# A two-layer diffusion backbone on one core: two thirds of the first modulation move into the steps of the first input projection, and three transfer orders change

## The chip, the cores and the metric

The kernel runs on one core of one Trainium2 chip, in float32 throughout. The metric is the device time of one execution in microseconds (us). A core has a matrix engine (PE, TensorE), a vector engine (DVE), a scalar engine (ACT), a general engine (POOL, GpSimd) and a queue engine (SP). Transfers are issued by SP, ACT or POOL; those of SP travel in queue q1, those of ACT in q10 and those of POOL in q0 (a software queue).

## The reference, cut to what matters

```python
for i in range(DEPTH):                       # DEPTH = 2, D = 1024
    mod_l = (act_c @ w_mod[i] + b_mod[i]).reshape(bsz, 6, 1, d)
    sh1, sc1, ga1, sh2, sc2, ga2 = [mod_l[:, j] for j in range(6)]
    mod_c = (act_cc @ w_mod[i] + b_mod[i]).reshape(6, d)
    ...
    p_l = ada_norm(x, g_mix[i], sh1, sc1) @ w_in[i]
    p_c = ada_norm(xc, g_mix[i], csh1, csc1) @ w_in[i]
    ...                                      # attention A and B, scan C, w_out, experts
```

`w_mod[0]` is a 1024 x 6144 matrix, 24 MB. The input projection uses only the first 2048 of the 6144 results (shift and scale, sh1 and sc1). The other four vectors (ga1, sh2, sc2, ga2) are first used in the stage behind the scan. For the C columns of the projection each row is mixed with the rows before and behind it: `pf = p + mu * (0.5 * (prev + nxt) - p)`.

## The kernel before

The program is a row of stages with a barrier behind each: one modulation stage, and then for each layer input projection, attention, scan, mix output and experts.

The modulation stage (`modulation_phase`) loads all of `w_mod[0]` as eight transfers of 3 MB in four buffers. For each of them PE runs twelve 512-column matmuls with two columns of `act` as weights (one for latent, one for context tokens), into the 32-row strips of three PSUM banks. Twelve DVE adds then bring in the bias, each on two partitions, and twelve stores write `s_mod`.

The input projection (`input_projection_phase`) runs over steps i = -1 to 20. There are NT = 10 tiles of 128 tokens, of which CT = 2 are context. In steps 0 to 9 PE projects the C columns (1920, in four chunks of 480), in steps 10 to 19 the attention columns (1280, in three chunks). Work is spread over steps: tile i + 1 is normalised and transposed in step i, tile i - 2 is mixed and goes through the low-rank products, tile i - 3 is finished and stored. The buffer `pf` holds a tile's mixed rows: `load_prev` (SP) copies the rows above into it, POOL's transfers (L546, L549) add the rows below, and `mix` on DVE waits for them.

The names that the texts use:

- `load_x(i + 2)` (SP, L381) brings the next row block; ACT squares it (L630), DVE takes the mean (`scale_row`, L710), POOL the root, DVE normalises (`norm_row`, L716 and L719), PE transposes (`turn_rows`, L868).
- `mix` (DVE, L724 to L728) does the LOW part, 384 columns, which PE needs for `turn_low` (L877), and then the MAIN part. `key_norm` (L732 to L738), `bonus` (L767, L771) and `gates` (L744, L746) follow.
- `directions` (L752 to L761) finishes tile i - 3, POOL then forms `kd_sum` and `rr` (L560, L563), which `bonus` needs.
- POOL's last work on a tile in its step is a root for `key_norm` (`st`, L574).
- `store_gb` (SP, L439) waits for `bonus`. `load_prev` (SP, L416 and L418) stands behind it, and `load_x` behind that.
- `turn_queries` (PE, L913) waits for DVE's work on an attention tile (L781 to L806).

In layer 1 (`FUSE`) the x of a tile is first completed with two gathered rows of expert results (`add_experts`, DVE L690 to L699, gathers on POOL L526, gate vector `GA`).

## Time and profile before

| | |
|---|---|
| runs | 4614.45 us median of 3 (4609.21 to 4629.31) |
| profiled execution | 4620.16 us, span 4618.4 us |
| PE busy | 4027.0 us (87%) |
| DVE busy | 2166.9 us (47%) |
| ACT busy | 1234.9 us (27%) |
| POOL busy | 647.8 us (14%) |
| modulation stage | 0 to 77.4 us |
| input projection of layer 0 | 77.4 to 636.2 us |
| input projection of layer 1 | begins at 2396.9 us |

The profile is one execution, with times in us from the start of its span. A busy PE is not PE at its peak, since matmuls are pipelined. What matters for a stage is what the last engine to finish there waits for, which the timeline shows: behind each row stands how long its engine was idle and who ended that.

### The profile page before, as it was taken

To read this page: it belongs to the slowest core of one execution; us is meant where nothing else is said; L and a number is where in the kernel's file an instruction comes from. 1 tells how busy PE (TensorE), PEld (TensorE's weight loads), DVE (VectorE), ACT (ScalarE), POOL (GpSimd) and SP (SyncE) were. 2 spreads that over 40 slices of the span, in tenths; PEclk is the share of its full clock that TensorE was granted. 3 is DMA by queue.
4 is the path that set the end of the run, shared out by engine and by line. 5 is a ranking of instruction groups with operands and counts; after the bars stand their busy time and mean duration, and the time that the engine had idled before them with its cause. 6 is when DMAs were issued, how large, how long until landed. Compare 5 with 4: busy or idle time off the path is not lost. (4 is left out here: it accounts for less than half of the span.)

```text
span 4618.4 us, 87911 instructions
## 1 busy us (share of the span) xinstructions
PE 4027.0 (87%) x37506; PEld 2342.5 (51%) x37506; DVE 2166.9 (47%) x2932; ACT 1234.9 (27%) x2042; POOL 647.8 (14%) x634
## 2 busy tenths in 40 slices
PE   4998979989999795999968988799899979588995
PEld 1443545658888353444424444366688865333332
DVE  1465437766666553111115864377666655311113
ACT  0221126753433110000012211177443422000001
POOL 0232310013121100000002433200011100000001
PEclk7999979999999896999989999899999989699997
DMA  8567450115332664998977875510323233589997
GB/s 345 146 187 208 141 125 26 30 51 164 103 125 91 249 249 200 394 425 332 414 312 246 228 215 152 132 33 24 97 75 90 76 110 130 244 366 374 374 428 326
DMA packets 250754, 927.42 MB, mean 201 GB/s; under 512 B 36820, under 2 KB 100244, under 8 KB 221728
## 3 DMA queue, kind: packets, MB, share of 16 engines
q1 hardware_dynamic: 203928, 750.02, 43.7%
q0 software_dynamic: 28704, 117.20, 8.7%
q10 hardware_dynamic: 17768, 55.00, 3.0%
q8 instruction: 281, 4.60, 0.4%
q14 instruction: 73, 0.60, 0.0%
HBM read 717.07 MB, written 165.77 MB: 191 GB/s over the span
## 5 line engine op out<-in xcount | busy, mean ns | idle before, releaser
L855 PE MATMUL ps<-w,hT 128*128 128x480 f32 (+3 forms) x2240 | 871.9, 548 | 1.4 <-ACT hT L641 1.4
L2920 PE MATMUL ps<-w,xT 128*32 128x512 f32 (+2 forms) x3104 | 676.3, 621 | 75.7 <-DMA w<-in_e_w 70.5
L855 PEld LDWEIGHTS ps<-w,hT 128*128 128x128 f32 x2240 | 429.5, 196 | 422.8 <-issue 399.6
L2920 PEld LDWEIGHTS ps<-w,xT 128*32 128x32 f32 (+2 forms) x3104 | 240.8, 139 | 472.5 <-issue 463.4
L2812 DVE TENSOR_TENSOR sg<-sg,ps 128x512 f32<-128x512 f32 x46 | 31.6, 688 | 875.0 <-ACT sg L2557 875.0
L1169 DVE TENSOR_REDUCE nm<-ps 128x1 f32<-128x1280 f32 (+1 forms) x216 | 295.9, 1370 | 138.7 <-PE ps L1260 138.7
L2920 PE MATMUL ps<-w,hT 128*32 128x512 f32 (+2 forms) x1552 | 326.6, 599 | 3.7 <-ACT hT L2548 3.7
L1260 PE MATMUL ps<-KT,qs 32*128 32x512 f32 (+3 forms) x1200 | 283.1, 589 | 51.4 <-DMA ident<-in_k_ident 23.9
L1127 ACT ACTIVATE work<-ps,nm 128x1280 f32<-128x1280 f32 (+1 forms) x216 | 265.9, 1231 | 97.3 <-DVE nm L1169 93.1
L2268 PE MATMUL ps<-w_out,yT 128*128 128x512 f32 x576 | 258.7, 608 | 14.6 <-ACT yT L2108 14.6
L619 ACT ACTIVATE po<-ps 128x480 f32<-128x480 f32 (+3 forms) x140 | 75.1, 539 | 617.4 <-PE ps L855 615.3
L1857 PE MATMUL ps<-T,G 64*64 64x64 f32 x6400 | 210.8, 219 | 19.9 <-issue 17.4
L1273 PE MATMUL ps<-ident,work 128*128 128x128 f32 x1312 | 215.9, 292 | 5.7 <-ACT work L1134 4.3
L1134 ACT ACTIVATE work<-ps 128x512 f32<-128x512 f32 (+1 forms) x400 | 193.9, 518 | 87.0 <-PE ps L1273 85.5
L1273 PEld LDWEIGHTS ps<-ident,work 128*128 128x128 f32 x1312 | 141.2, 144 | 148.1 <-issue 73.1
L1857 PEld LDWEIGHTS ps<-T,G 64*64 64x64 f32 x6400 | 199.0, 135 | 25.6 <-issue 24.0
L2920 PEld LDWEIGHTS ps<-w,hT 128*32 128x32 f32 (+2 forms) x1552 | 114.8, 134 | 182.6 <-issue 175.8
L2268 PEld LDWEIGHTS ps<-w_out,yT 128*128 128x128 f32 x576 | 110.6, 195 | 151.9 <-issue 136.0
L1572 POOL TENSOR_TENSOR G<-G,mask 128x512 f32<-128x512 f32 x72 | 91.7, 1275 | 642.9 <-ACT G L1624 641.4
L2518 POOL DMA_INDIRECT xg<-s_f,idx x46 | 43.4, 942 | 978.5 <-PE ps L2908 892.3
L2548 ACT ACTIVATE hT<-ps 128x512 f32<-128x512 f32 x46 | 27.5, 597 | 549.4 <-PE ps L2914 540.9
L1260 PEld LDWEIGHTS ps<-KT,qs 32*128 32x128 f32 (+1 forms) x1200 | 97.6, 195 | 136.0 <-issue 76.0
(340 smaller groups left out, 5656.0 us busy)
## 6 DMA issues: line engine op xcount, KB each, us to landing
w<-in_e_w SPq DMA_DIRECT2D x192, 2048.0 KB, 20.4
wt<-in_w_mod SPq DMA_DIRECT2D x8, 3072.0 KB, 24.6
w_mod<-in_w_mod POOLq DMA_DIRECT2D x3, 8192.0 KB, 30.4
s_ye<-yo ACTq DMA_DIRECT2D x46, 512.0 KB, 10.7
w<-in_w_in SPq DMA_DIRECT2D x12, 1920.0 KB, 15.8
ra<-s_scan SPq DMA_DIRECT2D x160, 128.0 KB, 3.0
kb<-s_scan SPq DMA_DIRECT2D x160, 128.0 KB, 2.9
s_ye<-zero POOLq DMA_DIRECT2D x68, 256.0 KB, 4.6
```

The source lines that it names most:

```text
L619: taken = act.activation(po[i % 3][:, a:b], ps[:, c, a - c0:b - c0], ACT.Copy)
L855: mm = pe.matmul(ps[:, c, a - c0:b - c0], hT[i % 2][:, t, :], w[:, c, t, a - c0:b - c0], start=(t == 0), stop=(t == DT - 1))
L1127: act.activation(dst[:, 0:pt.keys], SCORE[n % 2][:, 0:pt.keys], ACT.Exp, bias=nm[:, m:m + 1], accum_out=sums[:, par, m:m + 1]).then_inc(ex ...
L1134: act.activation(dst[:, t * P:(t + n) * P], ps[:, bank, 0:n * P], ACT.Copy).then_inc(pT_done, 1)
L1169: dve.tensor_reduce(nm[:, m:m + 1], SCORE[n % 2][:, 0:pt.keys], AX.X, ALU.max, negate=True).then_inc(max_done, 1)
L1260: mm = pe.matmul(SCORE[n % 2][:, k0:k0 + w], qs[par][at, q, :], KT[at, kb, k0:k0 + w], start=True, stop=True)
L1273: tr = pe.transpose(ps[:, bank, t * P:(t + 1) * P], src[:, (t0 + t) * P:(t0 + t + 1) * P], ident[:])
L1572: pool.tensor_tensor(reads, reads, mask[:, z, 0:C].unsqueeze(1).broadcast_to([P, CH, C]), ALU.mult).then_inc(masked, 1)
L1857: mm = pe.matmul(bank(j)[half[z], h, :], G[par][half[z], j, z, h, C:P], T[half[z], j, h, :], start=True, stop=True)
L2268: mm = pe.matmul(ps[:, PB(t) + c, :], yT[:, q, :], w[:, q, c * 512:(c + 1) * 512], start=(q == 0), stop=(q == DT - 1))
L2518: pool.indirect_dma_start(xg[b][:], None, net.f, bass.IndirectOffsetOnAxis(idx[:, k:k + 1], 0)).then_inc(x_in[b], 16)
L2920: mm = pe.matmul(ps[lo:hi, bank, :], xs[:, t, lo:hi], w[p % 3][:, t, cols], start=(t == 0), stop=(t == nt - 1), skip_group_check=len(tiles ...
```

## The change

The modulation stage now computes only the first third of `w_mod[0]` (2048 columns), as eight transfers of 1 MB in eight buffers, four matmuls each, one DVE add over 128 partitions and four stores.

The other two thirds are sixteen pieces of 1 MB, in steps 1 to 16 of the layer 0 projection. Piece i - 1 belongs to step i. POOL loads it (`load_piece`) at the end of step i - 1, into the one buffer `w_mod`. PE multiplies it (`modulate`) between the first and the second chunk of its step, into PSUM bank 7. DVE adds bank 7 to `res` (`add_piece`) between `norm_row` and `mix`. Behind pieces 7 and 15 POOL stores the third (`store_mod`) and waits until it has landed; behind the first of these it loads the next bias.

Three orders change beside that. In steps 9 and later of both layers SP does `store_gb` and `load_prev` ahead of `store_rv`, and DVE does `bonus` ahead of `mix`. At the opening of layer 1 SP waits for the first gathered rows before it loads `w`, and the load of the second x is issued by ACT. In the scan, the first wait for two memsets stands later.

```diff
 def modulation_phase(nc, net, ps):
...
-        wt = [sb(f"wt{b}", [P, 6 * D]) for b in range(WB)]
+        wt = [sb(f"wt{n}", [P, THIRD]) for n in range(DT)]
...
 # input_projection_phase, SP
+                if FUSE:
+                    sp.wait_ge(y_in, 32)
                 for c in sorted(range(len(C_CHUNKS)), key=lambda c: not runs(0, c)):
                     load_w(C_CHUNKS[c][0], c, ATT, C_CHUNKS[c][1])
...
                 for i in range(-1, LAST + 2):
+                    ends = i >= NT - 1
...
                         load_attn_w(1)
+                    if ends and is_tile(i - 3):
+                        store_gb(i - 3)
+                    if ends and is_tile(i - 1):
+                        load_prev(i - 1)
                     if is_tile(i - 2):
                         store_rv(i - 2)
...
-                    if is_tile(i - 3):
+                    if not ends and is_tile(i - 3):
                         store_gb(i - 3)
-                    if is_tile(i - 1):
+                    if not ends and is_tile(i - 1):
                         load_prev(i - 1)
-                    if i + 2 < NT:
+                    if i + 2 < NT and not (FUSE and i == -1):
                         load_x(i + 2)
...
 # POOL
+                def load_piece(n):
+                    if n > 0:
+                        pool.wait_ge(wm_used, n)
...
+                    pool.dma_start(w_mod[:], src).then_inc(wm_in, 16)
...
+                def store_mod(g):
+                    pool.wait_ge(mod_added, DT * (g + 1))
+                    for c in range(MOD_C):
+                        at = (1 + g) * THIRD + c * MOD_N
+                        pool.dma_start(net.mod[0][:, at:at + MOD_N], res[strip(c), :]).then_inc(mod_stored, 16)
+                    pool.wait_ge(mod_stored, 16 * MOD_C * (g + 1))
...
+                if PIECES:
+                    pool.memset(res[:], 0.0).then_inc(res_clear, 1)
+                    pool.wait_ge(res_clear, 1)
+                    load_bias(0)
+                    load_piece(0)
...
                 for i in range(-1, LAST + 1):
                     step(i)
+                    n = piece_of(i)
+                    if n is not None:
+                        if n + 1 < PIECES:
+                            load_piece(n + 1)
+                        if n % DT == DT - 1:
+                            store_mod(n // DT)
+                            if n + 1 < PIECES:
+                                load_bias(n // DT + 1)
...
 # ACT
                 for i in range(-1, LAST + 1):
                     step(i)
+                    if FUSE and i == -1:
+                        act.wait_ge(x_used, 1)
+                        act.wait_ge(x_st, 16)
+                        act.dma_start(x[:], stream_rows(net, layer, *segment(1))).then_inc(x_in, 16)
...
 # DVE
+                def add_piece(n):
+                    if n % DT == 0:
+                        dve.wait_ge(res_in, 16 * MOD_C * (n // DT + 1))
+                    dve.wait_ge(wm_used, n + 1)
+                    dve.drain()
+                    dve.tensor_tensor(res[:], res[:], ps[:, 7, :], ALU.add).then_inc(mod_added, 1)
...
                         norm_row(i)
+                    if piece_of(i) is not None:
+                        add_piece(piece_of(i))
...
+                    ends = i >= NT - 1
+                    if ends and is_tile(i - 3):
+                        bonus(i - 3)
                     if is_tile(i - 2):
                         mix(i - 2, LOW, low_done)
...
 # PE
+                def modulate(i):
...
+                    pe.wait_ge(wm_in, 16 * (n + 1))
+                    if i >= 3:
+                        pe.wait_ge(w_added, min(i - 2, NT))
+                    if n > 0:
+                        pe.wait_ge(mod_added, n)
+                    for c in range(MOD_C):
+                        mm = pe.matmul(ps[strip(c), 7, :], net.act[:, n % DT, :], w_mod[:, c * MOD_N:(c + 1) * MOD_N],
+                                       start=True, stop=True)
+                    mm.then_inc(wm_used, 1)
...
                     project(i, 0)
+                    modulate(i)
                     project(i, 1)
```

On PE, a middle step of the layer 0 projection stood so before, from one `turn_rows` (L868) to the next:

```order
L868 MATMUL ps<-ident,h 128x128 x8
L877 MATMUL ps<-ident,pf_1 128x128 x3
L855 MATMUL ps<-w,hT_1 128x480 x8
L888 MATMUL ps<-w_1,lt 128x512 x2
L896 MATMUL ps<-a_1,lt 128x512 x2
L855 MATMUL ps<-w,hT_1 128x480 x8
L901 MATMUL ps<-g_1,lt 128x512
L855 MATMUL ps<-w,hT_1 128x480 x16
L868 MATMUL ps<-ident,h 128x128 x8
```

The same step on PE with the change (line numbers are those of the changed kernel):

```order
L936 MATMUL ps<-ident,h 128x128 x8
L945 MATMUL ps<-ident,pf_1 128x128 x3
L923 MATMUL ps<-w,hT_1 128x480 x8
L958 MATMUL ps<-w_1,lt 128x512 x2
L966 MATMUL ps<-a_1,lt 128x512 x2
L923 MATMUL ps<-w,hT_1 128x480 x8
L971 MATMUL ps<-g_1,lt 128x512
L923 MATMUL ps<-w,hT_1 128x480 x8
L998 MATMUL ps<-w_mod,act 2x512 x4
L923 MATMUL ps<-w,hT_1 128x480 x8
L936 MATMUL ps<-ident,h 128x128 x8
```

The four matmuls of a piece (L998) now stand between the first and the second chunk of the next tile.

On SP, step 9 of layer 0 stood so before, from the attention weights on (L433 and L434 are `store_rv`, L439 is `store_gb`, L416 and L418 are `load_prev`):

```order
L393 DMA w<-in_w_in 128x8x480 x2
L433 DMA s_scan<-pf_1 128x512
L434 DMA s_scan<-pf_1 128x512
L393 DMA w<-in_w_in 128x8x320
L439 DMA s_gb<-gb 128x1024
L416 DMA pf_1<-po_1 1x16x120
L418 DMA pf_1<-po_1 112x1920
L418 DMA pf_1<-po_1 15x1920
```

The same place on SP with the change:

```order
L401 DMA w<-in_w_in 128x8x480 x2
L449 DMA s_gb<-gb 128x1024
L426 DMA pf_1<-po_1 1x16x120
L428 DMA pf_1<-po_1 112x1920
L428 DMA pf_1<-po_1 15x1920
L443 DMA s_scan<-pf_1 128x512
L444 DMA s_scan<-pf_1 128x512
L401 DMA w<-in_w_in 128x8x320
```

The four transfers of `store_gb` and `load_prev` have moved ahead of the two that wait for the mixed rows.

On POOL, the end of step 8 and the beginning of step 9 with the change (before, the row `L574 TENSOR_TENSOR st<-st,minus_half 128x8` was followed at once by the three transfers that add the rows below):

```order
L615 TENSOR_TENSOR st<-st,minus_half 128x8
L559 DMA w_mod<-in_w_mod 128x2048
L571 DMA s_mod<-res 2x512 x4
L564 DMA res<-in_b_mod 2x512 x4
L587 DMA pf_1<-po_1 112x1920
L587 DMA pf_1<-po_1 15x1920
L590 DMA pf_1<-po_1 1x16x120
```

A piece, four stores with a wait for their landing, and four loads of the bias have come between.

## Rows read from the trace of the kernel before

**Rows 1.** Timeline of the modulation stage: start, us, engine, line, operation [idle before <- releaser].

```profile
11.66 4.09 PE L258 MATMUL ps<-wt,act 128*2 128x512 f32 x24 [11.66 <-DMA wt<-in_w_mod]
...
63.77 2.76 PE L258 MATMUL ps<-wt,act 128*2 128x512 f32 x24 [1.99 <-DMA wt<-in_w_mod]
...
66.67 8.58 DVE L249 TENSOR_TENSOR res<-ps,bias 2x512 f32<-2x512 f32 x12 [63.42 <-PE ps L258]
...
77.36 0.36 SPq L381 DMA_DIRECT2D x<-in_ctx  x1
```

**Rows 2.** Timeline of one middle step of the layer 0 projection.

```profile
227.11 1.62 DVE L724 SCALAR_TENSOR_TENSOR pf<-pf,po 128x384 f32<-128x384 f32 x1
...
239.65 0.69 DVE L771 TENSOR_TENSOR gb<-pf,st 128x512 f32<-128x512 f32 x1
...
241.65 1.66 POOL L574 TENSOR_TENSOR st<-st,minus_half 128x8 f32<-128x8 f32 x1
...
243.04 2.19 SPq L381 DMA_DIRECT2D x<-in_x  x1
...
249.87 1.06 ACT L630 ACTIVATE h<-x 128x1024 f32<-128x1024 f32 x1 [2.73 <-DMA x<-in_x]
...
258.93 1.62 DVE L724 SCALAR_TENSOR_TENSOR pf<-pf,po 128x384 f32<-128x384 f32 x1
...
261.88 0.33 PE L877 MATMUL ps<-ident,pf 128*128 128x128 f32 x1 [1.68 <-DVE pf L728]
```

**Rows 3.** Engines in one step of the layer 0 projection: busy us (instructions), granted clock, DMA share, GB/s.

```profile
230.40:262.30 31.90, 30.23 (x88) 14.32 (x87) 22.60 (x25) 8.51 (x14) 11.92 (x9) 1.00 0.65 185
```

**Rows 4.** DMA issues of the whole program: KB each, median us from issue to landing.

```profile
w_mod<-in_w_mod POOLq DMA_DIRECT2D x3, 8192.0 KB, 30.4
```

**Rows 5.** Timeline of steps 9 to 11 of layer 0 (SP, POOL, ACT and DVE on the mixed rows).

```profile
375.46 1.74 POOL L546 DMA_DIRECT2D pf<-po  x2 [4.95 <-DMA pf<-po]
...
389.47 0.56 DVE L724 SCALAR_TENSOR_TENSOR pf<-pf,po 128x384 f32<-128x384 f32 x1 [13.69 <-DMA pf<-po]
...
409.55 0.57 ACT L619 ACTIVATE po<-ps 128x480 f32<-128x480 f32 x1 [1.98 <-PE ps L855]
...
413.53 1.74 POOL L546 DMA_DIRECT2D pf<-po  x2 [8.91 <-DMA pf<-po]
...
423.95 0.56 DVE L724 SCALAR_TENSOR_TENSOR pf<-pf,po 128x384 f32<-128x384 f32 x1 [13.56 <-DMA pf<-po]
...
437.43 1.66 POOL L574 TENSOR_TENSOR st<-st,minus_half 128x8 f32<-128x8 f32 x1
...
445.65 1.74 POOL L546 DMA_DIRECT2D pf<-po  x2 [6.56 <-DMA pf<-po]
...
455.99 0.56 DVE L724 SCALAR_TENSOR_TENSOR pf<-pf,po 128x384 f32<-128x384 f32 x1 [11.62 <-DMA pf<-in_k_zero]
```

**Rows 6.** Timeline of one attention step of the layer 0 projection.

```profile
495.15 17.35 PE L855 MATMUL ps<-w,hT 128*128 128x480 f32 x48
...
503.00 0.56 DVE L806 TENSOR_TENSOR po<-po,G 128x384 f32<-128x384 f32 x1
...
513.11 17.35 PE L855 MATMUL ps<-w,hT 128*128 128x480 f32 x48
```

**Rows 7.** Timeline of the opening of the layer 1 projection.

```profile
2410.03 0.75 DVE L690 TENSOR_SCALAR ya<-ya,gate 128x1024 f32<-128x1024 f32 x1 [34.20 <-DMA yb<-s_ye,row]
...
2443.56 1.97 PE L868 MATMUL ps<-ident,h 128*128 128x128 f32 x8 [11.52 <-DVE h L719]
...
2456.02 1.23 DVE L696 TENSOR_TENSOR ya<-ya,GA 128x1024 f32<-128x1024 f32 x1 [6.12 <-DMA GA<-s_mod]
```

**Rows 8.** Timeline of PE in steps 10 and 11 of layer 1.

```profile
2757.36 0.90 PE L877 MATMUL ps<-ident,pf 128*128 128x128 f32 x3 [7.87 <-DVE pf L728]
...
2790.06 0.90 PE L877 MATMUL ps<-ident,pf 128*128 128x128 f32 x3 [10.98 <-DVE pf L728]
```

**Rows 9.** Timeline of the first instructions of the layer 0 scan.

```profile
1009.19 0.52 POOL L1546 MEMSET state<- 128x512 f32 x1
```

More of the change, by code:

```diff
@@ L205, in modulation_phase @@
         act = net.act
-        wt = [sb(f"wt{b}", [P, 6 * D]) for b in range(WB)]
-        bias = sb("bias", [P, NBK, NW])
-        res = sb("res", [P, NBK, NW])
-        cond_in, sig_done, act_done, b_in = sem("cond_in"), sem("sig_done"), sem("act_done"), sem("b_in")
-        w_in = [sem(f"w_in{b}") for b in range(WB)]
-        w_used, added, stored = (sem(n) for n in ("w_used", "added", "stored"))
-        chunk = lambda t, c: t[32 * (c % QC):32 * (c % QC) + 2, c // QC, :]
-        def store(eng, first):
-            for c in range(first, NCH, 2):
-                eng.wait_ge(added, c + 1)
-                eng.dma_start(net.mod[0][:, c * NW:(c + 1) * NW], chunk(res, c)).then_inc(stored, 16)
+        wt = [sb(f"wt{n}", [P, THIRD]) for n in range(DT)]
+        bias = sb("bias", [P, MOD_N])
+        res = sb("res", [P, MOD_N])
+        cond_in, sig_done, act_done, b_clear, b_in = (
+            sem(n) for n in ("cond_in", "sig_done", "act_done", "b_clear", "b_in"))
+        w_in = [sem(f"w_in{n}") for n in range(DT)]
+        summed, added, stored = (sem(n) for n in ("summed", "added", "stored"))
         with nc.Block() as block:
@@ L234, in _ @@
                 act_e.activation(sig[:], cond[:], ACT.Sigmoid).then_inc(sig_done, 1)
-                for c in range(NCH):
-                    src = ins["b_mod"][0][c * NW:(c + 1) * NW].partition_broadcast(2)
-                    act_e.dma_start(chunk(bias, c), src).then_inc(b_in, 16)
-                store(act_e, 1)
-                act_e.wait_ge(stored, NCH * 16)
+                act_e.wait_ge(b_clear, 1)
+                for c in range(MOD_C):
+                    src = ins["b_mod"][0][c * MOD_N:(c + 1) * MOD_N].partition_broadcast(2)
+                    act_e.dma_start(bias[strip(c), :], src).then_inc(b_in, 16)
+                act_e.wait_ge(added, 1)
+                for c in range(1, MOD_C, 2):
+                    act_e.dma_start(net.mod[0][:, c * MOD_N:(c + 1) * MOD_N], res[strip(c), :]).then_inc(stored, 16)
             @block.vector
             def _(dve):
+                dve.memset(bias[:], 0.0).then_inc(b_clear, 1)
+                dve.memset(ps[:, 0, :], 0.0).then_inc(b_clear, 1)
                 dve.wait_ge(sig_done, 1)
                 dve.tensor_tensor(act[:].rearrange("p t j -> p j t"), cond[:], sig[:], ALU.mult).then_inc(act_done, 1)
-                dve.wait_ge(b_in, NCH * 16)
-                dve.wait_ge(w_used, DT)
-                for c in range(NCH):
-                    q = slice(32 * (c % QC), 32 * (c % QC) + 2)
-                    dve.tensor_tensor(chunk(res, c), ps[q, c // QC, :], chunk(bias, c), ALU.add).then_inc(added, 1)
+                dve.wait_ge(b_in, MOD_C * 16)
+                dve.wait_ge(summed, 1)
+                dve.tensor_tensor(res[:], ps[:, 0, :], bias[:], ALU.add).then_inc(added, 1)
             @block.tensor
@@ L345, in input_projection_phase @@
         A, B = slice(0, A_Q + A_KV), slice(A_Q + A_KV + V_W - B_V, QK_W + V_W - B_V)
+        PIECES = (6 * D // THIRD - 1) * DT if layer == 0 else 0
+        if PIECES:
+            w_mod, res = sb("w_mod", [P, THIRD]), sb("res", [P, MOD_N])
+        wm_in, wm_used, res_clear, bank_clear, res_in, mod_added, mod_stored = (
+            sem(n) for n in ("wm_in", "wm_used", "res_clear", "bank_clear", "res_in", "mod_added", "mod_stored"))
+        piece_of = lambda i: i - 1 if 0 <= i - 1 < PIECES else None
         is_tile = lambda j: 0 <= j < NT
@@ L705, in _ @@
                     dve.wait_ge(no_r, CT)
+                if PIECES:
+                    dve.memset(ps[:, 7, :], 0.0).then_inc(bank_clear, 1)
+                def add_piece(n):
[4 more added lines that the diff above has]
+                    dve.tensor_tensor(res[:], res[:], ps[:, 7, :], ALU.add).then_inc(mod_added, 1)
                 def scale_row(i):
@@ L823, in _ @@
                         key_norm(i - 2)
-                    if is_tile(i - 3):
+                    if not ends and is_tile(i - 3):
                         bonus(i - 3)
@@ L885, in lora @@
                         pe.wait_ge(w_added, j)
+                    if piece_of(i) is not None:
+                        pe.wait_ge(mod_added, piece_of(i) + 1)
                     for z in range(NZ):
@@ L1816, in end @@
                     def end(j):
+                        if i == 0 and j == 0:
+                            pe.wait_ge(ones_set, 2)
                         for z in range(NZ):
```

45 lines of the change are left out of this document (28 added, 17 removed).

## The prediction, written before the changed kernel was run

> **What bounds the kernel now.** I read the timeline of the first 80 us, then PE's timeline through both input projections, and wherever PE waits, all engines in that place. The page's own chain covers only the last experts, which the change doesn't touch.
>
> The modulation stage is a pure transfer stage. PE works on the first 3 MB at 11.66 and on the eighth at 63.77 [rows 1], so 21 MB take 52.1 us, 2.48 us per MB, and the first byte seems to move at 11.66 - 3 x 2.48 = 4.2 us. Behind the last load come 2.76 us of PE, 8.58 us of twelve small DVE adds and the stores, and the next stage begins at 77.36.
>
> In the projection's middle steps, `mix` starts at 227.11 and again at 258.93 [rows 2]: 31.8 us per step. PE is busy for 30.2 of 31.9 us [rows 3] and waits 1.68 us for `mix` [rows 2], so it isn't PE that sets the step, but a ring: `mix` to `bonus` on DVE (13.2 us, to 240.3), then SP gets to `load_prev` and behind it to the load of x (243.04), x lands and ACT squares it at 249.87, DVE does `directions` and `norm_row` and starts the next `mix` at 258.93. Whatever delays x or lies on DVE before `mix` lengthens each step.
>
> **The change part by part**, against the profiled execution (4620.16 us; the median of the runs is 5.7 us below it).
>
> *Modulation stage.* 8 MB end at 4.2 + 8 x 2.48 = 24.0. Four of the twelve matmuls are 2.76 / 3 = 0.9 us, one DVE add reads 512 PSUM columns (8.58 / 12 = 0.7 us; it is over 128 partitions, but a partition more costs no time), two stores per queue and their landing take 77.36 - 75.25 = 2.1 us plus about 0.9 us for issuing. End at about 28.9: **-48.4 us** (bounds -50 and -44; the latter if a 1 MB transfer with 8 KB runs has the rate of the row below).
>
> *Opening of layer 0.* Piece 0 shares the transfer engines with the weights, ahead of the second x, which PE waits for: 1 MB, **+2.5**.
>
> *Steps 1 and 2.* PE isn't kept waiting there: two times four matmuls, **+1.9** (0.9 each; at the pace of the first twelve, 4.09 us, 1.4 [rows 1]).
>
> *Middle steps, six rings (i = 2 to 8).* DVE's `add_piece` lies before `mix`, 0.7 us and a gap of 0.1: +0.8. PE's piece is done by then, as it comes behind the first chunk, and PE has its 1.7 us wait to take in its 0.9. The transfer is what costs. POOL issues it behind its root at 241.65 + 1.66 = 243.3 [rows 2], the very moment at which SP issues x (243.04) and ACT waits for it until 249.87. If the queues share the engines, x is late by up to the time of the whole piece: 2.5 us at the modulation stage's rate; 3.8 us at 30.4 / 8 per MB, the row of the same matrix in POOL's queue [rows 4]. If POOL's queue gets nothing until x is in, it is 0. I take 2.3, near the first, since the piece has started but isn't done when x lands. Ring +3.1, six times: **+18.6** (bounds 6 x 0.8 = 5 and 6 x 4.6 = 28).
>
> The Trainium skill ("DMA: Bandwidth & Descriptors", section Queues, rings and completion order) says that each DMA engine goes round between the queues for which it has work, a packet at a time. By that rule x is late by most of the piece, which speaks against the change; a queue served in order of issue would give a sum some 14 us lower.
>
> *Step 8 to 9.* POOL now issues piece 8, four stores, waits for them behind that piece, and issues four bias loads, before the transfers for `pf` that stood at 375.46 [rows 5]. With 0.9 us per issue (1.74 for two) and a piece on its way until about 378 they go at about 382.5, 7 us later and into the loads of the attention weights, which SP sends in this step. `mix` of tile 7 (389.47) is late by 5.5, and I add 1.5 for what then collides behind it: **+7** (bounds 2 and 10). `bonus`, `load_prev` and everything in this tail move along.
>
> *Tail, layer 0, steps 10 and 11.* `load_prev` of tile 8 goes some 10 us earlier, but POOL's transfers for tile 8 wait then for tile 9's last chunk, copied by 409.55 + 0.57 = 410.1, where they stood at 413.53 [rows 5]: 3.4 us. For tile 9 `load_prev` no longer waits for `mix` of tile 8; POOL's transfers for tile 9 then stand behind its root only, 437.43 + 1.66 = 439.1, less 3.4, less 1.45 for `bonus` that is no longer in between: 434.2 where they stood at 445.65. They land in 10.3 us as before (445.65 to 455.99), at about 444.5; `bonus` of tile 8 ends at about 445, so `mix` of tile 9 starts there and not at 455.99: 11 us, and its `gates` have one `bonus` less ahead: **-12.4** (bounds -3.4, if only the first wait moves, and -14). The piece of that step in front of POOL's transfers: **+1**.
>
> *Attention steps 12 to 16.* PE has no gap there (495.15 to 513.11, 17.95 us, of which 17.35 are chunks and the rest transposes, [rows 6]): 5 x 0.95 = **+4.8**. DVE now waits with a tile's query work for `modulate`, some 8 us into the step; its work took until 503.56, 8.5 us from the step's start, so it ends at 16.5 of then 18.9 us: hidden with 2 us to spare. If a piece lands too late, PE waits; upper bound 5 x 2 us more.
>
> *Layer 1 opening.* With `w` held back, the first gathered rows have only about 2.5 MB beside them, and come 2 to 4.5 us before 2410.03 [rows 7]. The second x no longer stands behind the weights, and PE doesn't wait 11.5 us at 2443.56 but perhaps 5. But the next tile is bound by `GA` (DVE waits for it until 2456.02), behind some 3 MB of constants on SP, which comes earlier only by what left that queue. I take **-6.5** (bounds 0 and -11).
>
> *Layer 1 tail.* The same as in layer 0, without pieces: PE's waits of 7.87 and 10.98 us [rows 8] shrink by 3.5 and by 8.5: **-12** (bounds -3.5 and -14.5).
>
> *Scan.* PE and DVE waited for a 0.52 us memset [rows 9], twice: **-1.3**.
>
> Sum: -48.4 + 2.5 + 1.9 + 18.6 + 7 - 12.4 + 1 + 4.8 - 6.5 - 12 - 1.3 = -44.8. The profiled execution would be 4575, the median of runs 4569.7: I say **4570**.
>
> **The rivals.**
>
> A. *The pieces cost x nothing* (x late by 0, POOL's stores hardly in the way). For it: the DMA share in a step is only 0.65 [rows 3]. Against: at the moment of issue the engines are busy. 13.8 + 4 us less: 4552. Chance 0.15.
>
> B. *The pieces cost more*: 3.8 us per ring, and 2 us of PE waiting in each of five attention steps. 9 + 10 us more: 4589. The row of 30.4 us speaks for it [rows 4]; that it is from another stage with other traffic, against. Chance 0.16.
>
> C. *The reorderings give almost nothing*, since the transfers that were moved ahead collide with the attention weights and with POOL's: only 3.5 us in each tail and 0 at the opening. 9 + 8.5 + 6.5 = 24 us more: 4594. For it: `load_prev` of tile 8 would be issued right behind 3.8 MB of weights. Chance 0.10.
>
> D. *Slower than before*: the piece isn't there when `modulate` asks for it. It has from 243.3 to about 252.8, 9.5 us, before it stops PE, and 1.7 us more are taken in by PE's wait. Since `modulate` stands in PE's order ahead of `turn_rows`, and DVE's `mix` waits for it too, each us beyond is a us per step, sixteen times. 44.8 / 16 = 2.8 us: it decides from a landing 14 us after the issue. At 18 us, it is +64 us on the sum: 4634, and more from there on. POOL's `pf` transfers took 14 us to `mix` (375.46 to 389.47, [rows 5]) under the attention weights, but no middle step has such traffic. Chance 0.05.
>
> The forecast as it stands has 0.54.
>
> **The numbers.** The forecast's own range is 4558 to 4582. The range 4550 to 4596 takes in A, B and most of C, and leaves out D and the far ends. A change of 0.5% (23 us) is about what a measurement can tell from none. Faster by more than that (below 4591): the forecast, A, more than half of B and a third of C, 0.82. Within it: the rest of B and C and a part of D, 0.14. Slower: D, 0.04.
>
> **What would show it.** In the profile of the changed kernel the projection begins at 29 instead of 77.4. In the middle steps `mix` recurs every 35 us, ACT waits longer for x at its square (L630 before), and PE's wait for `mix` grows to about 4 us; if the period stays at 32.6, A holds. At step 9 POOL's transfers for `pf` go out 7 us later relative to the step. From `mix` of tile 7 to `mix` of tile 9 it was 66.5 us (389.47 to 455.99); with the change it is about 55 in layer 0, and in layer 1 shorter by some 11 as well. If it is not, C holds. In steps 12 to 16 PE's step is 18.9 us. A PE wait with the new piece's load as releaser would be D's sign, and wrong for the forecast. It would be wrong too if the first stage's load ran slower by 8 KB runs, or if stages that I took as untouched moved.

## The result and the profile after

| | before | after |
|---|---|---|
| runs, median | 4620.02 us of 10 (4609.21 to 4634.41) | 4602.78 us of 10 (4591.99 to 4611.74) |
| ratio | | 0.9958, 95% interval 0.9947 to 0.9969 |
| profiled execution | 4620.16 us | 4607.37 us (span 4605.4) |

The change gains 0.42%, some 17 us where 45 were forecast. The stages, from both profiles (each begins with its first POOL instruction, the layer 1 projection with its first memset behind two gathers; in the last column before was profiled a second time):

| stage, us | before | after | difference | forecast | before again |
|---|---|---|---|---|---|
| modulation | 77.4 | 29.5 | -47.9 | -48.4 | 79.7 |
| projection 0 | 559.3 | 591.4 | +32.1 | +23.4 | 563.3 |
| attention 0 | 372.4 | 376.5 | +4.1 | 0 | 374.7 |
| scan and mix output 0 | 752.1 | 749.7 | -2.4 | -1.3 | 750.3 |
| experts 0 | 638.6 | 638.6 | 0 | 0 | 638.1 |
| projection 1 | 568.5 | 564.9 | -3.6 | -18.5 | 571.2 |
| attention 1 | 327.9 | 331.3 | +3.4 | 0 | 330.5 |
| the rest | 1322.2 | 1323.6 | +1.4 | 0 | 1317.4 |

The modulation stage is nearly as forecast. Timeline of the changed kernel, its last load, add and stores, and the next stage's first load (it answers to [rows 1]):

```profile
24.03 1.89 PE L260 MATMUL ps<-wt,act 128*2 128x512 f32 x8 [1.42 <-DMA wt<-in_w_mod]
...
26.06 0.69 DVE L251 TENSOR_TENSOR res<-ps,bias 128x512 f32<-128x512 f32 x1 [22.42 <-PE ps L260]
26.78 0.59 SPq L228 DMA_DIRECT2D s_mod<-res  x2
29.46 0.36 SPq L389 DMA_DIRECT2D x<-in_ctx  x1
```

A middle step in the changed kernel (it answers to [rows 2]): the adds of a piece (L768) and `mix` (L787) recur after 35.8 us, x is issued at 240.14, the piece at 240.40, and ACT has x at 250.95. PE takes up this piece at 250.79.

```profile
224.38 0.69 DVE L768 TENSOR_TENSOR res<-res,ps 128x512 f32<-128x512 f32 x1
224.99 0.85 DVE L787 SCALAR_TENSOR_TENSOR pf<-pf,po 128x384 f32<-128x384 f32 x1
...
238.78 1.66 POOL L615 TENSOR_TENSOR st<-st,minus_half 128x8 f32<-128x8 f32 x1
...
240.14 2.13 SPq L389 DMA_DIRECT2D x<-in_x  x1
240.40 0.64 POOL L559 DMA_DIRECT2D w_mod<-in_w_mod  x1
...
250.79 1.04 PE L998 MATMUL ps<-w_mod,act 128*2 128x512 f32 x8 [0.78 <-issue]
250.95 1.06 ACT L679 ACTIVATE h<-x 128x1024 f32<-128x1024 f32 x1 [6.69 <-DMA x<-in_x]
...
260.79 0.85 DVE L787 SCALAR_TENSOR_TENSOR pf<-pf,po 128x384 f32<-128x384 f32 x1
```

From x's issue to ACT it is 10.8 us, where it was 6.8: 4.0 us late, at about the same DMA share over the step (0.62, where it was 0.65). Engines in that step (us, busy us and instructions of PE, PEld, DVE, ACT, POOL; granted clock, DMA share, GB/s; it answers to [rows 3]):

```profile
227.16:262.96 35.80, 31.61 (x93) 14.26 (x94) 22.44 (x26) 8.47 (x14) 12.62 (x10) 1.00 0.62 195
```

Steps 8 and 9 in the changed kernel (they answer to the first row of [rows 5]). POOL waits 6.91 us for its stores to land, the transfers for the mixed rows go at 359.52, DVE's add waits 12.99 us for the bias, and `mix` of tile 7 starts at 372.39. Counted from `turn_low` of the step before (334.63; 357.24 before), the transfers go 6.7 us later and `mix` starts 5.5 us later, as forecast:

```profile
357.48 2.05 POOL L564 DMA_DIRECT2D res<-in_b_mod  x4 [6.91 <-DMA s_mod<-res]
359.52 1.78 POOL L587 DMA_DIRECT2D pf<-po  x2
...
366.15 0.69 DVE L768 TENSOR_TENSOR res<-res,ps 128x512 f32<-128x512 f32 x1 [12.99 <-DMA res<-in_b_mod]
...
372.39 0.56 DVE L787 SCALAR_TENSOR_TENSOR pf<-pf,po 128x384 f32<-128x384 f32 x1 [4.19 <-DMA pf<-po]
```

Tile 8 there, POOL's transfers and `mix` (13.6 us apart, where it was 10.4 in [rows 5]):

```profile
392.97 1.70 POOL L587 DMA_DIRECT2D pf<-po  x2 [6.50 <-ACT po L668]
...
406.60 0.56 DVE L787 SCALAR_TENSOR_TENSOR pf<-pf,po 128x384 f32<-128x384 f32 x1 [4.08 <-DMA pf<-po]
```

Attention steps with a piece in the changed kernel (they answer to [rows 6]): from one group of query transposes to the next 19.12 us, where it was 17.95; the piece is ready each time.

```profile
474.15 0.93 PE L983 MATMUL ps<-ident,po 128*128 128x128 f32 x7
474.91 6.61 PE L923 MATMUL ps<-w,hT 128*128 128x480 f32 x16
481.45 1.04 PE L998 MATMUL ps<-w_mod,act 128*2 128x512 f32 x8
482.42 11.01 PE L923 MATMUL ps<-w,hT 128*128 128x480 f32 x32
493.27 0.93 PE L983 MATMUL ps<-ident,po 128*128 128x128 f32 x7
```

The opening of layer 1 in the changed kernel (it answers to [rows 7]). The second row transposes stand 16.1 us behind the first (22.2 before), with a wait of 4.94 us where it was 11.52. The third wait 9.07 us, since DVE waits 15.92 us for `GA`. PE's step behind that wait (2453.5 to 2474) runs at a granted clock of 0.90, the same step of before at 1.00:

```profile
2382.72 0.34 SPq L389 DMA_DIRECT2D x<-s_x  x1
...
2406.05 1.94 PE L936 MATMUL ps<-ident,h 128*128 128x128 f32 x8 [30.34 <-DVE h L782]
...
2422.13 1.97 PE L936 MATMUL ps<-ident,h 128*128 128x128 f32 x8 [4.94 <-DVE h L782]
...
2433.16 0.51 SPq L395 DMA_DIRECT2D GA<-s_mod  x1
...
2444.29 1.23 DVE L749 TENSOR_TENSOR ya<-ya,GA 128x1024 f32<-128x1024 f32 x1 [15.92 <-DMA GA<-s_mod]
...
2453.50 1.97 PE L936 MATMUL ps<-ident,h 128*128 128x128 f32 x8 [9.07 <-DVE h L782]
```

Engines in that step, in the changed kernel and then before (columns as above):

```profile
2453.50:2474.00 20.50, 20.50 (x52) 10.57 (x53) 4.64 (x5) 3.37 (x6) 3.32 (x4) 0.90 0.50 144
```

```profile
2466.70:2487.20 20.50, 20.50 (x53) 9.74 (x52) 4.85 (x6) 3.71 (x7) 5.41 (x6) 1.00 0.66 166
```

Its tail, PE's waits (they answer to [rows 8]; 7.87 has grown to 9.60, 10.98 has shrunk to 5.00), and POOL's transfers for tile 8 with the `mix` that waits for them:

```profile
2730.69 1.72 POOL L587 DMA_DIRECT2D pf<-po  x2 [6.54 <-ACT po L668]
...
2740.23 6.30 SPq L428 DMA_DIRECT2D pf<-po  x2
...
2745.78 0.56 DVE L787 SCALAR_TENSOR_TENSOR pf<-pf,po 128x384 f32<-128x384 f32 x1 [8.42 <-DMA pf<-po]
...
2747.66 0.90 PE L945 MATMUL ps<-ident,pf 128*128 128x128 f32 x3 [9.60 <-DVE pf L791]
...
2772.26 0.90 PE L945 MATMUL ps<-ident,pf 128*128 128x128 f32 x3 [5.00 <-DVE pf L791]
```

### The profile page after: what moved, and what is told of

Its sections match the earlier page's. It is cut to its first block and busy times, and to the rows that moved or that the text cites. A ratio compares the mean times of both kernels' runs of the same rounds, so it can differ in the third digit from the quotient of the medians.

```text
span 4605.4 us, 87982 instructions
## 1 busy us (share of the span) xinstructions
PE 4031.4 (88%) x37506; PEld 2339.4 (51%) x37506; DVE 2170.1 (47%) x2940; ACT 1235.0 (27%) x2042; POOL 669.9 (15%) x667
## 5 line engine op out<-in xcount | busy, mean ns | idle before, releaser
L3006 PE MATMUL ps<-w,xT 128*32 128x512 f32 (+2 forms) x3104 | 674.4, 619 | 73.8 <-DMA w<-in_e_w 68.7
L2898 DVE TENSOR_TENSOR sg<-sg,ps 128x512 f32<-128x512 f32 x46 | 31.6, 687 | 871.0 <-ACT sg L2643 871.0
L1213 ACT ACTIVATE work<-ps,nm 128x1280 f32<-128x1280 f32 (+1 forms) x216 | 265.9, 1231 | 98.3 <-DVE nm L1255 94.2
L1943 PE MATMUL ps<-T,G 64*64 64x64 f32 x6400 | 210.1, 219 | 20.4 <-issue 17.8
```

The lines of the kernel that those rows point to most:

```text
L1213: act.activation(dst[:, 0:pt.keys], SCORE[n % 2][:, 0:pt.keys], ACT.Exp, bias=nm[:, m:m + 1], accum_out=sums[:, par, m:m + 1]).then_inc(ex ...
L1943: mm = pe.matmul(bank(j)[half[z], h, :], G[par][half[z], j, z, h, C:P], T[half[z], j, h, :], start=True, stop=True)
L3006: mm = pe.matmul(ps[lo:hi, bank, :], xs[:, t, lo:hi], w[p % 3][:, t, cols], start=(t == 0), stop=(t == nt - 1), skip_group_check=len(tiles ...
```

## The experiments

The theory: x is late because the piece's bytes share the transfer engines with it, in proportion to their number (S). The rivals: POOL's issue or the piece's own work on PE and DVE cost the time (T); the opening and the tails don't give what was forecast. "Ring" is the distance of PE's `turn_low` in the middle steps, in us, one number per step. A time with its range is the median of 4 executions (10 for both tails as before, 5 for the better versions), one without is that of a single execution.

**The piece at another moment.** POOL issues it in the middle of the step, behind its product `rr`.

```diff
                         pool.tensor_tensor(rr[:], rr[:], kd_sum[:], ALU.mult).then_inc(rks_done, 1)
+                    if quiet(i):                       # steps 3 to 12
+                        load_piece(piece_of(i) + 1)
```

> POOL issues each piece's load behind its product rr of the same step (in steps 3 to 12), some 17 us later than x, when the DMA rows show the engines nearly idle, and not behind its root at the moment at which SP issues x. All bytes, all matmuls and all adds stay. Theory (the collision with x costs the steps): the middle step falls from 35.9 us to about 32.7, five to six steps, and the layer 0 projection from 591 us to about 574; the kernel is 17 us faster than with the change, about 4586. Rival (the pieces cost by being on DVE, PE and POOL at all): the step stays above 35 and the time stays at 4603.

Measured: 4571.25 us (4563.23 to 4576.30), ratio 0.9885 (0.9866 to 0.9904): 31 us better than the change, where 17 were expected. In the profiles the layer 0 projection takes 564.6 us where it took 591.4: 19 of the 27 us are in the six rings, 6 in step 8 to 9, whose piece moved too. The ring went from 33.6, 36.1, 35.8, 35.5, 36.2 to 31.1, 31.1, 31.6, 32.1, 32.2, and ACT had x 6.7 to 7.5 us after its issue:

```profile
199.72 2.13 SPq L389 DMA_DIRECT2D x<-in_x  x1
...
207.22 1.06 ACT L683 ACTIVATE h<-x 128x1024 f32<-128x1024 f32 x1 [1.45 <-DMA x<-in_x]
...
217.43 0.64 POOL L559 DMA_DIRECT2D w_mod<-in_w_mod  x1
```

The work of a piece is all still there, so T's second half falls: the five rings take 31.6 us on average, as before (31.6).

**More and fewer bytes.** An additional 0.5 MB behind each piece, and pieces of an eighth and of half the bytes, in the same place.

```diff
                     pool.dma_start(w_mod[:], src).then_inc(wm_in, 16)
+                    if n > 0:
+                        pool.wait_ge(twin_in, 16 * n)
+                    pool.dma_start(twin[:], src[:, 0:THIRD // 2]).then_inc(twin_in, 16)
```

> The changed kernel, with half of each piece loaded a second time into a buffer that nobody reads, right behind the piece. The extra 0.5 MB is moved at the same moment. Theory (x waits for the bytes that POOL's queue has put beside it): the middle step grows by 1.2 us (0.5 MB at 2.5 us per MB) from 35.9 to about 37, if the queues share until the piece is in. Rival (x is not late by the bytes): the step stays at 35.9.

```diff
-                    pool.dma_start(w_mod[:], src).then_inc(wm_in, 16)
+                    pool.dma_start(w_mod[:, 0:THIRD // 8], src[:, 0:THIRD // 8]).then_inc(wm_in, 16)
```

> The changed kernel with pieces of an eighth of the bytes: each load brings 256 of the 2048 columns (128 KB), all instructions, waits and places as they are (so two thirds of the modulation vectors are computed from a buffer that is otherwise zero). Theory S, the transfer engines are shared and x is late by the piece's own bytes: 2.5 us per MB and some, so x is late by 0.5 us instead of 4.0, the ring recurs at 31.1 to 32.0 us instead of 35.8, and the layer 0 projection takes about 565 us instead of 591. Rival T, it is POOL's issue or the adds and matmuls of a piece, not its bytes: the ring stays at 35 to 36 us and the projection at 588 to 592.

> The changed kernel with pieces of half the bytes (1024 of the 2048 columns, 512 KB), all else as it is (two thirds of the modulation vectors are computed from a half zero buffer). Theory S, lateness in proportion to bytes: x late by 2.0 us, the ring at 33.5 to 34 us, the layer 0 projection about 577. Rival T, a fixed cost of a transfer in POOL's queue: 35 to 36 us and 588 to 592, as with whole pieces.

Measured in the layer 0 projection (the two small ones send other tokens to the experts, since their vectors differ, so that their later stages and whole times, 5436 and 5448 us, don't compare; with 0.5 MB more the whole is 4600.67 us):

| bytes behind x | x's issue to ACT, five steps | mean | ring, from the second step on |
|---|---|---|---|
| none (before) | 6.7, 6.8, 6.9, 6.3, 7.3 | 6.8 | 30.7, 31.8, 31.9, 31.2, 32.2 |
| 128 KB | 7.8, 7.6, 7.2, 7.8, 7.5 | 7.6 | 31.1, 31.6, 32.2, 32.8, 32.4 |
| 0.5 MB | 9.7, 10.4, 8.7, 10.6, 11.8 | 10.2 | 32.1, 35.4, 33.7, 35.6, 36.7 |
| 1 MB (the change) | 11.2, 11.1, 10.8, 10.5, 11.3 | 11.0 | 33.6, 36.1, 35.8, 35.5, 36.2 |
| 1.5 MB | 11.1, 12.6, 11.1, 11.1, 11.6 | 11.5 | 33.6, 37.5, 36.1, 36.0, 36.6 |

An issue in POOL's queue with few bytes costs at most 0.8 us: T falls. But S's proportion falls too: 0.5 MB, just the size of x, makes it late by 3.4 us, 1 MB by 4.2, and 1.5 MB by only 0.5 more (the ring's mean went from 35.4 to 36.0 us, where 37 was expected). Timeline of the kernel with pieces of half the bytes, x's issue and ACT's square:

```profile
272.08 2.15 SPq L389 DMA_DIRECT2D x<-in_x  x1
...
282.68 1.06 ACT L680 ACTIVATE h<-x 128x1024 f32<-128x1024 f32 x1 [6.45 <-DMA x<-in_x]
```

The same of the kernel with 0.5 MB more behind each piece; three times the bytes, 0.4 us more:

```profile
278.87 2.25 SPq L390 DMA_DIRECT2D x<-in_x  x1
...
289.93 1.06 ACT L683 ACTIVATE h<-x 128x1024 f32<-128x1024 f32 x1 [6.93 <-DMA x<-in_x]
```

Beyond 1 MB the bytes hardly count, and the landings show why. In the changed kernel the piece issued at 240.40 lands 10.3 us later, at 250.7, just ahead of ACT's start at 250.95. So the whole piece, twice the size of x, was through before ACT had x. With 0.5 MB more behind it, the piece lands at 289.7, again just ahead of ACT (289.93), and the additional load 2.6 us behind it. DMA of the changed kernel between 240 and 251.5 (packets, MB, rate; share of each queue; the piece's issue to landing):

```profile
DMA packets 623, 3.35 MB, mean 291 GB/s; under 512 B 77, under 2 KB 77, under 8 KB 495
q1 hardware_dynamic: 430, 1.92, 52.8%
q0 software_dynamic: 193, 1.42, 46.4%
w_mod<-in_w_mod POOLq DMA_DIRECT2D x1, 1024.0 KB, 10.3
```

At this rate 1 MB takes 3.6 us, an estimate that comes near the 4.2 us; the prediction had taken 2.48 us per MB from the modulation stage. The Trainium skill ("DMA: Bandwidth & Descriptors", section Queues, rings and completion order) has each DMA engine go round between the queues, a packet at a time. The trace agrees in that both queues move data side by side, and the prediction's "most of the piece" holds. That 0.5 MB cost 1.8 to 4.5 us, step against step, and mostly more than the 1.8 that it takes at the same rate, isn't explained.

**The piece in x's own queue.** Same bytes for pieces 1 to 7, on SP behind x, issued 2.2 us after x where POOL issued them 0.3 us after it.

```diff
+                        if piece_of(i) is not None:    # SP, behind load_x(i + 2)
+                            sp.wait_ge(wm_used, i)
+                            sp.dma_start(w_mod[:], src).then_inc(wm_sp, 16)
...
-                        if n + 1 < PIECES:
+                        if n + 1 < PIECES and i + 2 >= NT:
                             load_piece(n + 1)
```

> The changed kernel with pieces 1 to 7 issued by SP, right behind the load of x of the same step, instead of by POOL at that moment: same bytes, same work, nearly the same time of issue, another queue. Theory S, with the queues sharing the engines and one queue being served in order: x is through first, ACT's square stands 7 to 7.5 us behind x's issue (10.8 in the changed kernel), the ring recurs at 31.1 to 32 us, the layer 0 projection takes 565 to 568 us and the whole kernel about 24 us less than the changed one, ratio to before 0.989 to 0.991. Rival V, the bytes delay x whatever the queue: the ring stays at 35 to 36 us and the ratio at 0.996. Rival W, the piece on SP delays SP's own next transfers (the issue of 1 MB and what queues behind it): ring between, 33 to 35.

Measured: 4565.74 us (4562.44 to 4567.63), ratio 0.9880 (0.9864 to 0.9897). ACT has x 6.1 to 6.5 us after its issue, and the ring is 31.1 in all six steps. The kernel is 37 us better than the change, where 24 were expected. The layer 0 projection gives 22.8 of the 41 us between the two profiles; the rest lies in stages that this edit doesn't touch, and isn't explained (the granted clock over the whole span is 0.932 here and 0.926 in the change):

```profile
231.09 2.20 SPq L390 DMA_DIRECT2D x<-in_x  x1
233.33 0.42 SPq L514 DMA_DIRECT2D w_mod<-in_w_mod  x1
...
237.23 1.06 ACT L684 ACTIVATE h<-x 128x1024 f32<-128x1024 f32 x1
```

PE is now the bound there; one such step, with the columns as above:

```profile
220.06:251.16 31.10, 31.10 (x95) 14.32 (x94) 22.18 (x26) 8.51 (x15) 11.96 (x9) 1.00 0.73 224
```

V and W fall: it isn't the bytes alone. In x's queue the piece goes behind x and costs it nothing; in POOL's queue it cost nothing when it came 17 us later. What a piece in POOL's queue costs if it is issued 2 us later than in the change wasn't tried, so the queue and those 2 us aren't fully parted.

**Both tails as before.**

```diff
-                    ends = i >= NT - 1                 # SP, DVE
+                    ends = False
```

> The changed kernel with both tails in the order of before. Theory after the trace: the tail order is worth 4 us in layer 0, where PE with the pieces bounds it, and 8 in layer 1; undone, the layer 0 projection takes 595 us and that of layer 1 575, the kernel 4615. Rival (the prediction): 12 us each, 603 and 579.

Measured: 4613.62 us (4607.03 to 4620.36), ratio 0.9986 (0.9974 to 0.9998), so the tails are worth 11 us in the medians. In the profiles the layer 0 projection takes 603.1 (591.4) and the layer 1 projection 572.5 (564.9): 11.7 and 7.6, where 4 and 8 were expected. Counted from `turn_low` of step 9 to the first queries, and so without what varies ahead of the tail, the order is worth 9.9 us in layer 0 and 8.8 in layer 1. In layer 1 PE's waits are those of before again:

```profile
2754.61 0.90 PE L945 MATMUL ps<-ident,pf 128*128 128x128 f32 x3 [8.23 <-DVE pf L791]
...
2787.80 0.91 PE L945 MATMUL ps<-ident,pf 128*128 128x128 f32 x3 [11.48 <-DVE pf L791]
```

**Layer 1's opening as before**, and then three changes of it: no wait for the gathered rows; the third tile's gate vector, x, gain and shift on ACT behind its copies; the same as early as their buffers are free.

```diff
-                if FUSE:                               # SP
-                    sp.wait_ge(y_in, 32)
...
-                    if FUSE and i == -1:               # ACT: the load of the second x
...
-                    if i + 2 < NT and not (FUSE and i == -1):
+                    if i + 2 < NT:
```

> The changed kernel with the opening of the second layer as before: no wait for the gathered rows ahead of w, second x issued by SP. Theory after the trace: the opening as changed loses about 4 us until the third tile (PE stands 9 us for the gate vector and is at its lower clock after it), so undoing it gains 2 to 5 us in the stage, and the layer 1 projection takes 563 us where it takes 567. Rival (the prediction's step): undoing it costs 6 us, 573.

> The changed kernel without SP's wait for the gathered rows ahead of the weights of the layer 1 projection; the second x is still issued by ACT. Counted from SP's first load of the stage, PE's third row transposes stood at 69.0 us before, 70.8 with the change, 68.2 with the opening as before. Theory G, the gate vector for the third tile stands on SP behind the weights and the constants, and holding the weights back makes it later by 7 us just as the second x comes 7 us earlier: without the wait the second tile keeps its gain and the gate vector is issued about 7 us sooner, so the third transposes stand at 62 to 64 us and the projection takes 5 to 7 us less than the changed one (558 to 560 us). Rival H, without the wait the second x collides with the weights and nothing is gained: second transposes at 44 to 46 us, third at 68 to 70.

> The changed kernel with its wait, but the third tile's gate vector, x, gain and shift are issued by ACT as soon as their buffers are free, instead of by SP behind the weights and the constants. Theory G: SP's place is what makes the third tile late; third row transposes at 62 to 64 us from the stage's first load (70.8 with the change), right behind PE's 20.5 us on the second tile's step, and the projection 5 to 7 us shorter than the changed one. Rival I, the constants and weights still in flight delay these loads wherever they are issued: third transposes at 68 us or later.

```diff
                             act.dma_start(rows(net.x, (i + 1) * P), x[:]).then_inc(x_st, 16)
+                        if FUSE and i == 0:
+                            act.dma_start(GA[:], net.mod[layer - 1][0][5 * D:6 * D].partition_broadcast(P)).then_inc(ga_in, 16)
+                            act.wait_ge(x_used, 2)
+                            act.wait_ge(x_st, 32)
+                            act.dma_start(x[:], stream_rows(net, layer, *segment(2))).then_inc(x_in, 16)
```

> The changed kernel, with the third tile's gate vector and x of layer 1 issued by ACT right behind its square of the second tile (in the run before they stood behind ACT's copies of the second chunk, 22 us later), and gain and shift right behind the transposed rows. Theory G, the third tile is late because its gate vector is issued late: it then lands before DVE asks for it (DVE waited 14.9 to 15.9 us for it), and PE's third row transposes stand at 62 to 63 us from the stage's first load instead of 69.2 (issued later by ACT) and 70.8 (by SP), right behind the 20.5 us of PE's step; the layer 1 projection takes 555 to 560 us. Rival I, the constants and the weights in flight delay it at any place: third transposes at 67 us or later.

| | PE's second, third row transposes, us from the stage's first load | issue of `GA` for the third tile, from there | first `turn_low`, from the stage's start | layer 1 projection |
|---|---|---|---|---|
| before (two profiles) | 46.7, 68.9 and 46.2, 68.7 | 50.3 and 49.7 | 93.6 and 93.3 | 568.5 and 571.2 |
| the change | 39.4, 70.8 | 50.4 | 97.4 | 564.9 |
| opening as before | 45.7, 68.2 | 49.4 | 92.9 | 563.8 |
| no wait for the rows | 39.7, 68.8 | 48.0 | 94.8 | 560.6 |
| gate vector on ACT, late | 39.6, 69.2 | 55.8 | 96.6 | 560.7 |
| gate vector on ACT, early | 39.4, 62.0 | 34.1 | 86.6 | 554.3 |

The opening as before was timed: 4591.76 us (4589.88 to 4604.17), ratio 0.9934 (0.9918 to 0.9951), if anything better than with the new one. The last three took 4590.19, 4587.11 and 4579.37 us, one execution each. The second tile does come 6 to 7 us earlier, as forecast, and all of it is lost at the third. Taking the wait away or moving the loads to ACT behind its copies brought little, so that theory G looked wrong; but on ACT behind its copies the gate vector was issued even later, at 2428.61. Issued at 2406.94 it is there when DVE asks, DVE doesn't wait for it at 2420.26, and PE runs on from its step without a wait. The other three loads moved with it, so their shares aren't parted. Timeline of that kernel:

```profile
2406.94 0.45 ACTq L683 DMA_DIRECT2D GA<-s_mod  x1
...
2420.26 1.23 DVE L758 TENSOR_TENSOR ya<-ya,GA 128x1024 f32<-128x1024 f32 x1
...
2434.80 1.09 PE L945 MATMUL ps<-ident,h 128*128 128x128 f32 x8
```

**Both thirds stored at the end.**

```diff
-                        pool.dma_start(res[strip(c), :], ins["b_mod"]...
+                        pool.dma_start(res[strip(c), g, :], ins["b_mod"]...
...
-                        if n % DT == DT - 1:
-                            store_mod(n // DT)
+                        if n == PIECES - 1:
+                            store_mod(0)
+                            store_mod(1)
```

> The changed kernel with a result buffer for each third, both biases loaded at the opening and both thirds stored behind the last piece, so that POOL has no four stores, no wait for them and no bias loads between piece 8 and its transfers for the mixed rows of tile 7. Theory 'POOL is held there': in the changed kernel POOL waited 6.9 us for the stores and 2 us each went into issuing, and step 8 to 9 of PE took 39.6 us; without it that step takes 34 to 36 us, and PE's first transposes of queries come 4 to 6 us earlier in the layer 0 projection. Rival 'the attention weights and piece 8 make the step long': it stays at 38.5 us or more.

Measured: step 8 to 9 takes 34.6 us, where it was 39.6, so POOL was held by its stores. But the projection takes 591.1, 0.3 less: it lost 2.2 us up to the first `turn_low` (99.1 for 96.9), where POOL now loads both biases, and 2.4 in the six rings. Kernels with the changed kernel's own layer 0 projection have 96.9 to 98.8, 207.7 to 209.1 (210.7 here) and 37.0 to 39.7 there, so of the 5 us up to 2.7 can be chance. Why the rings are longer isn't settled.

**Before, once more.**

> The kernel before, unchanged, profiled a second time. Question: are the attention stages really longer in the changed kernels (layer 0: 375 to 379 us against 372.4 in the one profile of before; layer 1: 330 to 332.5 against 327.9), though no instruction of them was changed? Theory 'noise of one profile': this second profile of before has 375 to 378 and 330 to 332 us. Rival 'the change costs something there': it has again 372.4 and 327.9 within 0.5 us. The middle ring should recur at 31.8 us and the layer 1 projection take 568 to 569 us by both.

Its numbers are the last column of the first table. Stages that the change doesn't touch differ by 0.5 to 5 us between two profiles of one kernel, as much as between before and after. That the attention stages are mostly longer in the changed kernels (372.8 to 378.7 and 328.8 to 334.1, against 372.4 to 374.7 and 327.9 to 330.5 before) may be an effect of 1 to 3 us; it stays open.

**A better version.** Pieces 1 to 7 on SP behind x, pieces 8 to 12 on POOL in mid-step, the early gate vector; then the same with both thirds stored at the end.

> Three edits on the changed kernel: pieces 1 to 7 on SP behind the load of x; pieces 8 to 12 on POOL but behind its product rr in the middle of the step instead of at its end; layer 1's gate vector, x, gain and shift early on ACT. From the parts: 4566 (pieces on SP alone) less 3 for steps 8 to 10 of layer 0, less 6 for the opening of layer 1: 4557, ratio to before 0.985 to 0.988. If the parts don't add, it stays at 0.988.

> The same as the kernel with pieces on SP and the early gate vector, and in addition a result buffer for each third with both stored at the end, so that POOL isn't held by stores in step 8. Theory 'POOL is held there': 2 to 4 us less than that kernel, ratio 0.9845 to 0.987. Rival, the gain is given back in the next steps, as with the store alone (step 8 to 9 was 5 us shorter there and the projection only 0.3 us): the same ratio within 0.0005.

Measured: 4551.83 us (4547.14 to 4558.08), ratio 0.9848 (0.9829 to 0.9866), the best of all, 51 us better than the change (4557 was expected); with the late store 4560.74 (4544.82 to 4562.85), 0.9859 (0.9837 to 0.9880), no better. The projections take 557.6 and 554.9 us in the first of them, so the parts add: 33.8 and 10.0 us less than in the change. In the second, `mix` of tile 8 waits 9.85 us for POOL's transfers where it waits 3.88 in the first, so the place of the stores shifts what collides in the next step.

## Why the prediction was wrong

It said 4570, within 4550 and 4596; the time is 4602.8, above even rival C's 4594 and below D's 4634. Of the 32 us by which the profiled executions miss the sum, 8.7 are in the layer 0 projection, 14.9 in that of layer 1, 7.7 in the scan and in stages it took as untouched (single ones of which differ by up to 5 us between two profiles of before), and 0.5 in the modulation.

- *Modulation stage, -48.4*: -47.9. The transfers were right to 0.1 us. PE's last four products took 1.89 us instead of 0.9; the working's own terms add up to 28.6, not 28.9.
- *Opening and steps 1 and 2 of layer 0, +4.4*: +4.9 up to the first `turn_low`. Right, as far as a number that varies by 2 us between kernels with the same opening can show.
- *Six rings, +18.6*: +20.4. The mechanism was right, and the sum came near by luck: two of its terms were off in opposite ways. x is late by 4.2 on average, not 2.3, which was rival B's price. The add before `mix` cost nothing: `mix`'s first operation took 1.62 us in [rows 2] and takes 0.85 behind the add. And the first two steps grew by only 1.2 and 2.9. PE's wait for `mix` stayed at 1.7 and didn't grow to 4.
- *Step 8 to 9, +7*: +5.5, by the mechanism named (POOL's transfers 6.7 us later); the late store undoes it. In the second profile of before this step is 2.1 us longer, so the size is uncertain.
- *Tail of layer 0, -12.4, and the piece in it, +1*: -4.5 together. The order gives 9.9 of the 12.4. The term that was most mis-sized is the piece: without the order, steps 9 to 11 take 37.3 and 34.6 us where they took 34.5 and 32.0, so pieces cost 5.4 there, not 1. From `mix` of tile 7 to that of tile 9 it is 62.5 us, where 55 were forecast.
- *Attention steps, +4.8*: +5.8; PE never waited for a piece there. In two middle steps it did, 0.78 and 1.20 us (250.79 and 322.46): the pieces landed 10.3 and 10.7 us after their issue, beyond the 9.5 us of rival D's account, but inside the further 1.7 that it gave PE's wait. So D is out, by less than it looks. Its price was wrong too: 64 us more than before is 4679, not 4634.
- *Layer 1 opening, -6.5*: +3.8 up to the first `turn_low` (97.4 for 93.6; all profiles with this opening have 97.3 to 98.3), +2.7 up to step 9. **This is the step that failed most.** The first rows came 1.2 us earlier, not 2 to 4.5. The second tile came 7 us earlier, as forecast, but the third 1.9 later. The prediction said itself that the third tile is bound by `GA` behind the constants on SP, and that it "comes earlier only by what left that queue". It didn't come earlier at all: with `w` issued 9 us later, SP reached `GA` at 50.4 us from the stage's first load, where it was 50.3, and DVE had it at 61.6 (59.2). PE's longer wait for it was followed by a slower step (28.7 us where it was 26.7, at a granted clock of 0.90 for 1.00). The early loads on ACT show that their place in SP's order was the cause: 62.0 for 70.8 us. SP's wait for the rows was only 2 us of it, as the kernel without it shows.
- *Layer 1 tail, -12*: -6.4 (7.6 when undone). From `mix` of tile 7 to that of tile 9 it is 6.4 us less, where 11 were forecast. The second wait shrank by 8.1 us from `turn_low` to `turn_low`, as forecast (8.5). The first didn't, it grew by 1.7: POOL's transfers for tile 8 do go 3.3 us earlier, but `mix` gets them after 15.1 us instead of 10.0. The `load_prev` of the next tile, which the change moved ahead, is issued from 2737.9 to 2746.5, in the middle of them, where it stood at 2768 before. With the order undone (the kernel with both tails as before) the last of POOL's three transfers lands 9.2 us after its issue, as in before (8.9), and 13.9 in the changed kernel. That it is this `load_prev` they collide with, and not another transfer of the new order, is read from the trace and wasn't tried by itself; in layer 0 the same transfers took 13.6 instead of 10.4 us.
- *Scan, -1.3*: PE no longer waits for the memset and begins 0.19 us behind POOL's first instruction there instead of 0.71 (997.29 and 997.48; 1009.11 and 1009.82 before). That shows 0.5 of the 1.3; the scan and mix output are 2.4 us shorter, but vary by about as much.

Rival A is out, and D. B was right in the price of the ring's x, and C in that the opening gives nothing and, in layer 1's first wait, that a transfer which is moved ahead collides. What the chances lacked is parts of B and C together with an opening that loses: the range held each alone, and they came at once.

## What to carry to other kernels

A large transfer in a second queue delays a small one that the critical chain waits for: here 1 MB beside 0.5 MB cost 4.2 us, half of it already 3.4, and another 0.5 MB behind it only 0.5 more. In the same queue behind the small one it cost nothing. A price per MB should be taken from a stretch with the same traffic, not from a stage in which one queue has the engines to itself. Where a load is brought forward, follow the queue to the next load in it that someone waits for: the gain ends there unless that load comes forward too. And costs that are each bounded by themselves should be added up at their bad ends when they can have one cause, as here the rings and both tails had busy transfer engines.

## What the runs showed beside this

- DVE and POOL operations that ran at once were longer: `mix`'s first operation (128x384) took 1.62 us when 1.2 us of it lay beside POOL's `rr` (227.11, [rows 2]), 0.85 when 0.4 us did (224.99 in the changed kernel), and 0.56 alone (372.39). `rr` took 2.14 there and 1.27 with DVE idle (379.40 before). The add that reads PSUM took 0.69 us beside `rr` and without it.
- Eight 1 MB loads in eight buffers came 2.46 us apart (PE at 21.57 and 24.03), the rate of the 3 MB ones (2.48 us per MB); splitting them finer cost nothing that shows.
- With PE as the only bound, a projection step with a piece took 31.1 us, less than the 31.8 of before without one. The first of the rings, in which PE didn't wait before either, went from 29.9 to 31.1: a piece of 1 MB per step for 1.2 us of PE.
